# First modulation by tiles, with four up tiles side by side

### Which function is being tuned?

```python
ml = _modulation(c, ada_w[i], ada_b[i])                 # silu(c) @ ada_w + ada_b, split in six
mc = _modulation(c_ctx[None, :], ada_w[i], ada_b[i])
hl = _modulate(x, ml[0], ml[1])                         # x * (1 + scale) + shift
hc = _modulate(xc, mc[0], mc[1])
yl, yc = _mlstm_mixer(hl, hc, need_ctx, m_w_up[j], m_conv_w[j], ...)   # first: h @ m_w_up
```

### Which lines change?

The host orders the shift's weights by output tile, and three tiles of the scale's likewise. For each channel tile SyncE issues three loads (shift weights 512 KB, scale weights 512 KB, input 256 KB) behind one semaphore, with the first four weight units between them. TensorE makes the shift of a tile by eight fp32 matmuls with a 128x128 weight block stationary and the condition's two columns moving; for tiles 0 to 2 eight more make the scale. VectorE still makes the scale of tiles 3 to 7 by dot products, now inside the loop over the tiles. The `up` front covers two groups (four tiles in four banks), with the weight units of these groups interleaved, and the columns of tile k+2 are issued behind the products of tile k. The 14 `keep_busy` matmuls, the row copy and the transposes go. The cut diff:

```diff
@@ -55,7 +55,9 @@
-FRONT = {"up": 1, "f0in0": 2, "dkv": 1, "dkr": 1, "wo0": 2, "wo1": 2, "zg1": 2, "kv0": 2, "g0in0": 2, "g1in0": 2}
+FRONT = {"up": 2, "f0in0": 2, "dkv": 1, "dkr": 1, "wo0": 2, "wo1": 2, "zg1": 2, "kv0": 2, "g0in0": 2, "g1in0": 2}
+WIDE = ("up",)
+SCALED_BY_PE = 3
@@ -96,6 +98,14 @@
+    def unit(self, g, c):
+        return self.u0 + (2 * c + g if self.name in WIDE and g < 2 else g * self.nch + c)
+    def units(self):
+        return sorted(((g, c) for g in range(len(self.groups)) for c in range(self.nch)), key=lambda gc: self.unit(*gc))
...
@@ -326,7 +336,7 @@
                 m_lo = sb("m_lo", [P, 16, T], F32R, inner, LINE)
             with ExitStack() as inner:
                 og = sb("og", [P, 16, T], F32, inner)
-        shift_row = og[0:2, 8:10, :].rearrange("p t n -> p (t n)")
+        shift_in = og[:].rearrange("p t n -> p (t n)")
         MT = wgt[:, :].rearrange("p (t n) -> p t n", n=T)
         WD = wgt[:, 0:3072].rearrange("p (d n) -> p d n", d=2)
         mneg = wgt[:, 3840:3872].rearrange("p (d b h) -> p d b h", d=2, b=4)
@@ -466,26 +476,38 @@
         @block.sync
         def _(sp):
             sp.dma_start(cond[:], A["cond"]).then_inc(sem("cond_in"), 16)
-            sp.dma_start(crow[:].rearrange("p v k -> p (v k)"), A["crow"][0:1, :].broadcast_to([P, 2 * D])).then_inc(sem("crow_in0"), 16)
-            for i in range(4):
-                pair = slice(i * 2 * UNIT, (i + 1) * 2 * UNIT)
-                sp.dma_start(qk[:].rearrange("p t n -> p (t n)")[:, pair], A["ada0"][4 + i]).then_inc(sem(f"scale_in{i}"), 16)
-                for k in (2 * i, 2 * i + 1):
-                    sp.dma_start(xv[:, k * UNIT:(k + 1) * UNIT], A["ada0"][i][:, (k % 2) * UNIT:(k % 2 + 1) * UNIT])\
-                        .then_inc(sem(f"shift_in{k}"), 16)
-                if i == 0:
-                    for name, tile in (("ones", ones[:]), ("ident", ident[:]), ("vec1", vec1[:]), ("bg", small[0:4, 0:4]),
-                                       ("lam", small[0:32, 56:64])):
-                        sp.dma_start(tile, A[name]).then_inc(sem("consts_in"), 16)
-            ada_out = 0
-            for u in range(len(UNITS)):
+            def weights(u):
                 if u >= RING:
                     sp.wait_ge(sem("w_split"), u - RING + 1)
                 n = A["units_width"][u]
                 sp.dma_start(raw[:, w_slot(u), 0:n], A["weights"][u, :, 0:n]).then_inc(sem(f"raw_in{w_slot(u)}"), 16)
-                if u == 0:
-                    for i in range(2):
-                        sp.dma_start(MT[:, 4 * i:4 * i + 4, :], A["x0"][:, 4 * i:4 * i + 4, :]).then_inc(sem(f"x0_in{i}"), 16)
+            def first_inputs(m):
+                at = slice(m * UNIT, (m + 1) * UNIT)
+                sp.dma_start(shift_in[:, at], A["ada0"][m]).then_inc(sem(f"first_in{m}"), 16)
+                sp.dma_start(qk[:].rearrange("p t n -> p (t n)")[:, at], A["ada0"][8 + m]).then_inc(sem(f"first_in{m}"), 16)
+                sp.dma_start(MT[:, m, :], A["x0"][:, m, :]).then_inc(sem(f"first_in{m}"), 16)
+            first_inputs(0)
+            sp.dma_start(vec1[:], A["vec1"]).then_inc(sem("vec1_in"), 16)
+            weights(0)
+            weights(1)
+            first_inputs(1)
+            first_inputs(2)
+            sp.dma_start(crow[:].rearrange("p v k -> p (v k)"), A["crow"][0:1, :].broadcast_to([P, 2 * D])).then_inc(sem("crow_in0"), 16)
+            first_inputs(3)
+            for name, tile in (("ones", ones[:]), ("ident", ident[:]), ("bg", small[0:4, 0:4]), ("lam", small[0:32, 56:64])):
+                sp.dma_start(tile, A[name]).then_inc(sem("consts_in"), 16)
+            weights(2)
+            weights(3)
+            for m in range(4, 8):
+                first_inputs(m)
+            ada_out = 0
+            for u in range(RING, len(UNITS)):
+                weights(u)
                 while ada_out < len(ADA_MACS) and (ada_out < ADA_RING or ADA_MACS[ada_out - ADA_RING][0] + RING - 1 <= u):
                     if ada_out >= ADA_RING:
@@ -556,22 +578,51 @@
         def _(pe):
             nsq, ncall, nacc, nln = [0], [0], [0], [0]
-            def first_modulation():
+            def modulation_columns(m):
+                bank, at = 4 + m % 4, m * UNIT
+                if m >= 4:
+                    pe.wait_ge(sem("mod_first"), m - 3)
+                pe.wait_ge(sem(f"first_in{m}"), 48)
                 for k in range(8):
-                    pe.wait_ge(sem(f"shift_in{k}"), 16)
-                    for half in range(2):
-                        at = k * UNIT + half * T
-                        mm = pe.matmul(PS[0:2, 4 + half, :], cond[:, 0, k, :], xv[:, at:at + T], start=(k == 0), stop=(k == 7))
-                        if k == 7:
-                            mm.then_inc(sem("shift_mm"), 1)
-                pe.wait_ge(sem("consts_in"), 80)
-                for half in range(2):
-                    pe.wait_ge(sem("shift_row"), half + 1)
-                    for m in range(4 * half, 4 * half + 4):
-                        mm = pe.transpose(PS[:, 6 + half, 2 * m:2 * m + 2], shift_row[:, m * P:(m + 1) * P], ident[0:2, 0:2])
-                    mm.then_inc(sem("ada_sum"), 1)
-                keep_busy(14, 3)
+                    mm = pe.matmul(PS[:, bank, 0:2], shift_in[:, at + k * P:at + (k + 1) * P], cond[:, 0, k, :], start=(k == 0), stop=(k == 7))
+                if m < SCALED_BY_PE:
+                    w = qk[:].rearrange("p t n -> p (t n)")
+                    for k in range(8):
+                        mm = pe.matmul(PS[:, bank, 2:4], w[:, at + k * P:at + (k + 1) * P], cond[:, 0, k, :], start=(k == 0), stop=(k == 7))
+                mm.then_inc(sem("mod_mm"), 1)
+            def first_front(hi, lo):
+                ph = LIN["up"]
+                def product(g, m, k):
+                    c, kk = divmod(k, ph.kc)
+                    u, t = ph.unit(g, c), ph.t0 + 2 * g + m
+                    if m == 0 and kk == 0:
+                        pe.wait_ge(sem("w_split"), u + 1)
+                    at = kk * ph.width + m * P
+                    w = (w_hi[:, w_slot(u), at:at + P], w_lo[:, w_slot(u), at:at + P])
+                    for i, (a, b) in enumerate(((w[0], hi(k)), (w[0], lo(k)), (w[1], hi(k)))):
+                        mm = pe.matmul(PS[:, t, :], a, b, start=(k == 0 and i == 0), stop=(k == 7 and i == 2))
+                    if k == 7:
+                        mm.then_inc(sem("tile_done"), 1)
+                    elif m == 1 and kk == ph.kc - 1:
+                        mm.then_inc(sem("unit_used"), 1)
+                modulation_columns(0)
+                modulation_columns(1)
+                for k in range(OUTER):
+                    pe.wait_ge(sem("h_lo"), k + 1)
+                    for g, m in ((0, 0), (0, 1), (1, 0), (1, 1)):
+                        product(g, m, k)
+                    modulation_columns(k + 2)
+                for g, m in ((0, 0), (0, 1), (1, 0), (1, 1)):
+                    for k in range(OUTER, 8):
+                        if (g, m) == (0, 0):
+                            pe.wait_ge(sem("h_lo"), k + 1)
+                        product(g, m, k)
             def linear(name, hi, lo, ready=(), each=None, behind=None, between=None):
@@ -741,14 +792,14 @@
             pe.wait_ge(sem("cond"), 1)
-            first_modulation()
             h0 = (lambda k: h0_hi[:, k, :], lambda k: h0_lo[:, k, :])
             mx = (lambda k: m_hi[:, k, :], lambda k: m_lo[:, k, :])
             heads = (hs_hi, lambda k: m_lo[:, k, :])
             hx = lambda full: (lambda k: columns_at(h_hi, k, full), lambda k: columns_at(h_lo, k, full))
             hl = (lambda k: h_hi[:, k, LAT], lambda k: h_lo[:, k, LAT])
             hid = lambda full: (lambda k: columns_at(hid_hi, k, full), lambda k: columns_at(hid_lo, k, full))
-            front(("up",), *h0, ("h_lo", 0))
+            first_front(*h0)
+            pe.wait_ge(sem("consts_in"), 64)
             linear("up", *h0)
             linear("v", *mx, each=("mixer_lo", 0))
@@ -1272,17 +1323,14 @@
             act.wait_ge(sem("cond_in"), 16)
             act.activation(cond[:].rearrange("p a b c -> p (a b c)"), cond[:].rearrange("p a b c -> p (a b c)"),
                            ACT.Silu).then_inc(sem("cond"), 1)
-            act.wait_ge(sem("crow_in0"), 16)
-            act.activation(crow[:].rearrange("p v k -> p (v k)"), crow[:].rearrange("p v k -> p (v k)"), ACT.Silu)\
-                .then_inc(sem("crow"), 1)
-            split_to(1)
-            for half in range(2):
-                act.wait_ge(sem("shift_mm"), half + 1)
-                act.activation(shift_row[:, half * T:(half + 1) * T], PS[0:2, 4 + half, :], ACT.Copy).then_inc(sem("shift_row"), 1)
             for t in range(8):
+                if t == 3:
+                    act.wait_ge(sem("crow_in0"), 16)
+                    act.activation(crow[:].rearrange("p v k -> p (v k)"), crow[:].rearrange("p v k -> p (v k)"), ACT.Silu)\
+                        .then_inc(sem("crow"), 1)
```

(82 more changed lines are left out.)

### What did one profiled run look like?

One profiled execution on the slowest core, in us unless ns is written; L12 is line 12 of the kernel. 1 busy time (PEld: TensorE's weight loads), 2 busy tenths in 40 slices (PEclk: granted clock), 3 DMA queues, 4 the chain that ended last, 5 costly groups with the idle time before them and its releaser, 6 DMA issues.

```text
span 2420.7 us, 31469 instructions
## 1 busy us (share of the span) xinstructions
PE 2328.6 (96%) x12378; PEld 1953.7 (81%) x12378; DVE 1686.3 (70%) x2755; ACT 1011.9 (42%) x1585; POOL 31.5 (1%) x65
## 2 busy tenths in 40 slices
PE   7999999999999999999899999999999999989998
PEld 4888878877787888887788999667788888768998
DVE  7776567456588886778768778787675455776665
ACT  3332232256634322224555555655431332465543
POOL 0000000010000000000000000000000000000000
PEclk9999999999999999999999999999999999999999
DMA  8355535542442454433314564212245344323554
GB/s 353 104 206 203 185 139 202 183 172 105 154 160 90 156 181 174 144 140 116 126 53 142 183 201 150 70 53 79 93 164 205 131 181 174 100 71 105 192 183 132
DMA packets 99419, 360.33 MB, mean 149 GB/s; under 512 B 11128, under 2 KB 14584, under 8 KB 97352
## 3 DMA queue, kind: packets, MB, share of 16 engines
q1 hardware_dynamic: 94888, 341.46, 40.5%
q0 software_dynamic: 4384, 16.86, 2.0%
HBM read 350.94 MB, written 5.24 MB: 147 GB/s over the span
## 4 chain that ended last, share of the span: by engine, by line
PE 81%; DVE 11%; ACT 5%; issue 2%; DMA 1%; SPq 1%; DVEq 0%; ACTq 0%
PE PS L607 62%; PE PS L635 3%; PE PS L808 3%; DVE w_lo L1886 2%; PE PS L1024 2%; ACT w_hi L1240 2%; PE PS L850 1%; PE PS L1215 1%; PE PS L824 1%; DVE conv L2691 1%; DMA raw<-in_weights 1%; PE PS L1139 1%; ACT probs L1748 1%; PE PS L954 1%; DVE h_lo L2308 1%
## 5 line engine op out<-in xcount | busy, mean ns | idle before, releaser
L1886 DVE TENSOR_TENSOR w_lo<-raw,w_hi 128x1024 fp32r<-128x1024 f32 (+1 forms) x456 | 543.2, 1209 | 286.3 <-ACT w_hi L1240 284.9
L1240 ACT ACTIVATE w_hi<-raw 128x1024 fp32r<-128x1024 f32 (+1 forms) x456 | 460.6, 1041 | 480.8 <-PE PS L607 444.1
L607 PE MATMUL PS<-h_hi,w_hi 128*128 128x256 f32 (+1 forms) x1472 | 481.1, 335 | 6.6 <-DVE w_lo L1886 3.5
L607 PE MATMUL PS<-h_hi,w_lo 128*128 128x512 f32 (+1 forms) x1416 | 475.5, 336 | 0.0
L607 PE MATMUL PS<-h_lo,w_hi 128*128 128x512 f32 (+1 forms) x1352 | 457.4, 338 | 0.0
L607 PEld LDWEIGHTS PS<-h_hi,w_hi 128*128 128x128 f32 x1472 | 273.4, 188 | 36.8 <-DVE w_lo L1886 4.6
L607 PE MATMUL PS<-hid_hi,w_hi 128*128 128x512 f32 (+1 forms) x864 | 290.0, 336 | 1.6 <-DVE w_lo L1886 1.6
L607 PEld LDWEIGHTS PS<-h_hi,w_lo 128*128 128x128 f32 x1416 | 266.6, 188 | 28.1
L607 PE MATMUL PS<-hid_lo,w_hi 128*128 128x512 f32 (+1 forms) x864 | 288.8, 334 | 0.0
L607 PE MATMUL PS<-hid_hi,w_lo 128*128 128x512 f32 (+1 forms) x864 | 288.6, 334 | 0.0
L607 PEld LDWEIGHTS PS<-h_lo,w_hi 128*128 128x128 f32 x1352 | 254.5, 188 | 28.1 <-issue 0.2
(11 more groups left out here) (434 smaller groups left out, 3763.6 us busy)
## 6 DMA issues: line engine op xcount, KB each, us to landing
raw<-in_weights SPq DMA_DIRECT2D x434, 512.0 KB, 4.5
ada_ring<-in_ada SPq DMA_DIRECT2D x176, 512.0 KB, 3.7
raw<-in_weights SPq DMA_DIRECT2D x22, 384.0 KB, 4.1
qk<-in_ada SPq DMA_DIRECT2D x4, 1024.0 KB, 10.7
xv<-in_ada SPq DMA_DIRECT2D x8, 512.0 KB, 12.0
m_hi<-h_spill POOLq DMA_DIRECT2D x4, 1024.0 KB, 8.1
wgt<-in_x SPq DMA_DIRECT2D x2, 1024.0 KB, 19.5
h_spill<-h_hi POOLq DMA_DIRECT2D x1, 2048.0 KB, 7.5
```

Of the source, the lines that this page charges most:

```text
L607: mm = pe.matmul(out, a, b, start=(k == 0 and i == 0), stop=(k == ph.k_tiles - 1 and i == 2))
L1240: act.activation(w_hi[:, s, 0:w], raw[:, s, 0:w], ACT.Copy).then_inc(sem("w_hi"), 1)
L1886: dve.tensor_tensor(w_lo[:, s, 0:w], raw[:, s, 0:w], w_hi[:, s, 0:w].bitcast(F32), ALU.subtract)\
```

### What were the times without the change?

| what | value |
|---|---|
| time, median of 3 runs | 2418.72 us (2418.67 to 2424.69) |
| the profiled execution's own time | 2422.58 us |
| its span in the profile | 2420.7 us |
| TensorE busy | 2328.6 us (96%) |
| VectorE busy | 1686.3 us (70%) |
| ScalarE busy | 1011.9 us (42%) |
| chain that ended last | PE 81%, DVE 11%, ACT 5% |
| one split on VectorE (w_lo, 128x1024), L1886 | 1209 ns |
| one split on ScalarE (w_hi, 128x1024), L1240 | 1041 ns |
| one `up` tile on VectorE: m_lo, then three convolution steps (L2054, L2032, L2037, L2040) | 0.68, 0.80, 0.75 and 0.75 us |

### What was expected?

Loads no longer bind; TensorE's columns, then VectorE's tiles do. Tile 3 at 27 us plus about 29.5 us gives 57 us, matmuls 61.5, waiting 65, against 59.1 before: 6 us slower, 2424 us, range 2414 to 2432 us.

### Faster or slower?

Run time went up by 0.63%.

The changed kernel takes 2436.91 us (median of 4 runs, 2434.86 to 2439.6) against 2421.46 us for the kernel before (4 runs): a ratio of 1.0063, 95% interval 1.0048 to 1.0079, about 0.0063 x 2421 = 15 us slower.

The account below looks back on a forecast made before the run.

Parts of the forecast that it names:

- VectorE's row: From tile 3 at about 27 us, VectorE takes some 5.3 us a tile; five tiles and two splits make about 29.5 us.
- the third group of `up`: Matmuls behind the two front groups: forecast to start at 65 us, against 59.1 us in the kernel before.
- the order of the limits: At the start, loads no longer bind; TensorE's fp32 columns delay tile 3 to about 27 us, then VectorE's tiles set the pace.
- the price of the columns: TensorE's fp32 columns: about 0.24 us per matmul, 3.9 us for each of tiles 0 to 2, 1.9 us for the others.
- Cold first columns could add a little: Remark behind the 6 us sum: the first column matmuls on TensorE might run cold; no size given.
- The stretch behind the last low part: From 57 us: remaining 21 matmuls end at 61.5 us, then evacuating two tiles before splits holds TensorE 3.5 us, to 65 us.
- Loads and the four tiles: First tile's loads in at about 7 us, last at about 37 us, not binding; all four `up` tiles finish almost together.

### Why was the prediction wrong?

I forecast 2424 us, 2414 to 2432, with loads no longer binding, TensorE's fp32 columns and then VectorE's row of tiles in the way, and the third group of `up` starting at 65 us, 6 us behind the kernel before. The change came out slower, as forecast, and the order of the limits held; but it cost 15 us and not 6, outside the range, and 0.55 of the chances stood on a change within 0.3%.

- **The main cause of the measured outcome is that making the modulation's columns on TensorE holds up the first three tiles, and most of this is TensorE's low clock.** With seven eighths of the column work left out the kernel was 11 us faster than the change (2426.53 us). With the same number of column matmuls, but 128 columns wide instead of two, so that they and the products ran at 2.4 GHz from about 11 us to 55 us, it was 7 us faster (2431.65 us), and the third group of `up` came 6.3 us earlier (66.96 us against 73.22). So about 7 of the 11 us are the low clock.
- **The step that failed is the price of the columns.** I took 0.12 us a record (the profile shows two records for each fp32 matmul), "3.9 us for each of tiles 0 to 2", from 128-column matmuls that the kernel before ran at 2.4 GHz. Tiles 0 and 1 took 6.8 us each (0.213 us a record) and the first 12 products 4.75 us instead of 2.7. So tile 2's columns ended at 30.2 us, not 23, and tile 3 started at 33.84 us, not 27: 6.8 us of the 8.2 us by which the third group came later than forecast.
- **The low clock was left as a remark.** "Cold first columns could add a little" stood behind the sum. The kernel before showed it at work: its first shift matmuls were 0.85 us apart and those from 16 us on 0.43. Two of its windows of TensorE (span, us, busy and count, granted clock, DMA share, GB/s) have four of them in 2.5 us, then six:

```profile
12.50:15.00 2.50, 2.50 (x4) 1.00 0.98 390
...
17.50:20.00 2.50, 2.50 (x6) 1.00 0.99 413
```

- **What the low clock did here.** The two-column matmuls ran from 7.5 to 21.2 us at the lower level; the records became fast behind the first nine products, at 25 us, and the granted clock fell to 0.50 (1.2 GHz) in the next columns, between 28 and 29 us. The Trainium skill, "TensorE: Matmul & The Clock Gate", section "What's actually happening", says that the default state is throttled and activity releases the throttle. The trace agrees for the products; the two-column matmuls ran throttled for all of their first 13.6 us. The change also took out 14 matmuls of 128 columns that kept TensorE busy ahead of the products; no run put them back, so whether they would have kept the clock up is not shown.
- **VectorE's row held.** Forecast 29.5 us for five tiles and two splits (its terms, 5 x 5.3 and 2 x 1.2, add up to 28.9), measured 29.8 us. It is a real but smaller cost: with the dots cut to 32 channels the kernel took 2432.54 us and the third group came 5.7 us earlier.
- **The stretch behind the last low part was priced 1.5 us too short.** I forecast 4.5 us for the last 21 matmuls and then 3.5 us of waiting, 8 us together; measured were 9.5 us (63.68 to 73.22 us). VectorE sets this stretch: its evacuation of the first two `up` tiles began 2.44 us behind the last low part, and with the first split behind it took 7.1 us. These 7.1 us are the same with the columns widened, with the columns cut, with the dots cut and with both cut. The last 21 matmuls themselves took 7.8 us, the first 13 of them at 1.2 GHz, but that moved little: with the dots cut the first two still ran at 2.4 GHz, and the evacuation began 2.07 us behind the low part, 0.37 us sooner. The Trainium skill, "TensorE: Matmul & The Clock Gate", section "Wait — 56ns, not 53.3ns?", gives N / 1.2 GHz from start to start when cold, 426.7 ns at N = 512; the trace has 0.427 us there. Tile 3's 6.8 us and these 1.5 us make up the 8.2 us, but for 0.1 us.
- **Loads and the four tiles were judged right, with one limit.** In the changed kernel no load held TensorE up behind the first; but with the 128-column matmuls, near the price that I had forecast, TensorE waited 1.75 us for the second tile's loads (to 14.65 us), so loads stopped binding there only because the columns were slow. With columns and dots both cut the kernel took 2415.44 us, 0.9969 of the kernel before, so neither holds it back. That kernel leaves out most of the modulation's sums, so what the two would gain in a whole kernel is not shown. With two tiles instead of four and all else as in the change it took 2440.39 us, no better than the change.

### What carries over to other kernels?

Price a small matmul at the clock that it will run at and not at that of the row it is read from: here a record with two moving columns took 0.213 us and one with 128 took 0.12 us, and the products behind paid for the low clock as well; repeating the columns 64 times was enough to gain 7 us. When work is spread over engines tile by tile, add up each engine's row per tile and the hand-offs between them; here freed loads only moved the limit to TensorE and then to VectorE, which sets the pace even behind the last tile.

### What did the runs show of the hardware?

- Sixteen fp32 records (eight matmuls) with a 128x128 block stationary took 3.55 us at 1.2 GHz and 1.84 us at 2.4 GHz with 2 moving columns, and 1.95 us at 2.4 GHz with 128: the moving columns were almost free, the level of the clock was not.
- Two-column matmuls back to back from 7.5 to 21.2 us ran at 1.2 GHz throughout; with 128 columns in their place the records were at 2.4 GHz from the second sixteen on, at 11 us.
- The column of the granted clock can read 1.00 where records run at half speed, ahead of the first change that it shows: so from 7.5 to 25 us in the changed kernel, and up to 45 us with two tiles in the front, where columns still took 0.213 us a record. Durations have to be looked at beside it.
